# Expert items of a decoder block: the turned rows of the first half taken ahead of the weights' parts of the same step

### What does this kernel compute?

```python
def expert_block(args):
    xb, e = args
    gu = jnp.matmul(xb, w_up[e]) + b_up[e]
    g, u = gu[:, :D_FF], gu[:, D_FF:]
    g = jnp.minimum(g, SWIGLU_LIMIT)
    u = jnp.clip(u, -SWIGLU_LIMIT, SWIGLU_LIMIT)
    act = (u + 1.0) * (g * jax.nn.sigmoid(SWIGLU_ALPHA * g))
    return jnp.matmul(act, w_down[e]) + b_down[e]
```

### What does the change do?

In ScalarE's program the second sigmoid and the take of ACT0 stand ahead of `high(6)`; before, `high(6)` was first, then the sigmoid, the take and `high(7)`. In VectorE's program `glu(1)` and the take of ACT0 stand ahead of `low(6)`; before, `low(6)` was ahead of both. Every instruction is still executed, with the same operands and the same semaphores.

```diff
                             for s in range(SUBS):
-                                if s == 7:
-                                    take(ACT0, 4 * j + ACT0, hidT_hi, 0)
                                 if s == 9:
                                     take(ACT1, 4 * j + ACT1, hidT_hi, 1)
...
+                                if s == 6:
+                                    sigmoid(1)
+                                    take(ACT0, 4 * j + ACT0, hidT_hi, 0)
                                 if not (tail and s == 8):
                                     high(s)
-                                if s in (2, 6):
-                                    sigmoid(s // 4)
+                                if s == 2:
+                                    sigmoid(0)
...
                             low(5)
                             clamp_gate(1)
-                            low(6)
                             glu(1)
                             take(ACT0, 4 * j + ACT0, hidT_hi, hidT_lo, 0)
+                            low(6)
                             low(7)
```

### What did one profiled run look like?

One profiled execution on the slowest core, in us unless ns is written; L12 is line 12 of the kernel. 1 busy time (PEld: TensorE's weight loads), 2 busy tenths in 40 slices (PEclk: granted clock), 3 DMA queues, 4 the chain that ended last, 5 costly groups with the idle time before them and its releaser, 6 DMA issues.

```text
span 2575.0 us, 44401 instructions
## 1 busy us (share of the span) xinstructions
PE 2424.6 (94%) x15950; PEld 1871.3 (73%) x15951; DVE 1695.8 (66%) x2269; ACT 1278.7 (50%) x1589; POOL 284.4 (11%) x181
## 2 busy tenths in 40 slices
PE   4999999899987999699999999999999999999997
PEld 4878787666655788577777777777777777777775
DVE  5342400035678455779788786799979996778776
ACT  4232311135567033456566554567656665566555
POOL 1000000000000110011111111211111111211211
PEclk9899999858999999699999999999999999999998
DMA  6122221310001433478888877899879987788768
GB/s 206 47 76 87 63 89 45 124 68 19 26 25 67 151 117 112 140 283 310 277 297 298 284 278 250 280 383 353 303 270 389 351 293 271 265 314 296 268 229 282
DMA packets 236710, 533.36 MB, mean 207 GB/s; under 512 B 15259, under 2 KB 33979, under 8 KB 236507
## 3 DMA queue, kind: packets, MB, share of 16 engines
q1 hardware_dynamic: 195472, 455.83, 48.7%
q0 software_dynamic: 18352, 57.95, 8.8%
q10 hardware_dynamic: 22811, 18.58, 2.2%
HBM read 486.74 MB, written 45.57 MB: 207 GB/s over the span
## 4 chain that ended last, share of the span: by engine, by line
PE 35%; DVE 11%; issue 7%; ACT 2%; DMA 2%; DVEq 1%; ACTq 0%; POOL 0%; SPq 0%; POOLq 0%
PE psum L276 8%; PE psum L278 8%; PE psum L277 8%; PE psum L2092 5%; DVE wlo L1955 5%; DVE mlo L1955 2%; PE psum L2046 2%; DMA raw<-w_up_dram 2%; ACT mhi L1802 1%; PE psum L2069 1%; PE psum L2076 1%; DVE up_part L1970 1%; DVEq L1659 1%; DVE gate_part L1961 1%; DVE gate_part L1966 1%
## 5 line engine op out<-in xcount | busy, mean ns | idle before, releaser
L1955 DVE TENSOR_TENSOR wlo<-raw,whi 128x2048 fp32r<-128x2048 f32 x256 | 585.0, 2285 | 118.1 <-ACT whi L1802 116.1
L1802 ACT ACTIVATE whi<-raw 128x2048 fp32r<-128x2048 f32 x256 | 487.2, 1911 | 191.6 <-DMA raw<-w_up_dram 155.2
L1955 DVE TENSOR_TENSOR mlo<-mraw,mhi 128x2048 fp32r<-128x2048 f32 x128 | 292.5, 2285 | 63.5 <-ACT mhi L1802 63.5
L276 PE MATMUL psum<-whi,xT_hi 128*128 128x512 f32 x768 | 311.0, 405 | 0.0
L277 PE MATMUL psum<-wlo,xT_hi 128*128 128x512 f32 x768 | 305.0, 397 | 0.0
L278 PE MATMUL psum<-whi,xT_lo 128*128 128x512 f32 x768 | 304.8, 397 | 0.0
L1802 ACT ACTIVATE mhi<-mraw 128x2048 fp32r<-128x2048 f32 x128 | 241.5, 1913 | 22.9 <-DMA mraw<-w_down_dram 21.8
L276 PE MATMUL psum<-whi,hT_hi 128*128 128x512 f32 (+3 forms) x600 | 235.7, 393 | 1.2 <-PE psum L278 1.2
L277 PE MATMUL psum<-wlo,hT_hi 128*128 128x512 f32 (+3 forms) x600 | 233.4, 389 | 0.0
L278 PE MATMUL psum<-whi,hT_lo 128*128 128x512 f32 (+3 forms) x600 | 231.3, 386 | 0.0
L276 PEld LDWEIGHTS psum<-whi,xT_hi 128*128 128x128 f32 x768 | 145.3, 189 | 38.6 <-issue 8.3
(11 more groups left out here) (283 smaller groups left out, 4690.9 us busy)
## 6 DMA issues: line engine op xcount, KB each, us to landing
raw<-w_up_dram SPq DMA_DIRECT2D x196, 1024.0 KB, 7.3
mraw<-w_up_dram SPq DMA_DIRECT2D x66, 1024.0 KB, 8.4
raw<-w_down_dram SPq DMA_DIRECT2D x64, 1024.0 KB, 7.5
mraw<-w_down_dram SPq DMA_DIRECT2D x64, 1024.0 KB, 6.7
raw<-w_in_dram SPq DMA_DIRECT2D x16, 1024.0 KB, 6.4
gate_d<-stage ACTq DMA_DIRECT2D x32, 256.0 KB
side<-gate_d POOLq DMA_DIRECT2D x32, 256.0 KB, 3.0
xin<-x_dram POOLq DMA_DIRECT2D x8, 512.0 KB, 4.5
```

The source lines that it names most:

```text
L276: pe.matmul(dst, x_hi, w_hi, start=first, stop=False)
L1802: act.activation(mhi[m % MRING][:, :, :], mraw[m % MRING][:, :, :], ACT.Copy).then_inc(m_hi, 1)
L1955: dve.tensor_tensor(mlo[m % MRING][:, :, :], mraw[m % MRING][:, :, :], mhi[m % MRING][:, :, :].bitcast(f32), ALU.subtract).then_inc(m_lo, 1)
```

### What were the times without the change?

| | before |
|---|---|
| time, median of 3 runs | 2560.54 us (2557.24 to 2579.55) |
| the profiled execution: time, span | 2576.74 us, 2575.0 us |
| TensorE (PE) busy | 2424.6 us, 94% of the span |
| VectorE (DVE) busy | 1695.8 us, 66% |
| ScalarE (ACT) busy | 1278.7 us, 50% |
| chain of waits: PE, DVE, ACT, DMA | 35%, 11%, 2%, 2% |
| 1600 to 1800 us: PE, DVE, ACT busy of 200 us | 195.90, 167.13, 128.19 us |
| granted TensorE clock, mean of the span | 0.959 |

### What happened to the run time?

The kernel now needs 3.7% more time.

| | before | after |
|---|---|---|
| time, median | 2565.35 us (2557.24 to 2579.55, 4 runs) | 2660.15 us (2642.32 to 2676.58, 4 runs) |
| ratio, 95% interval | | 1.0367 [1.0295, 1.0439] |
| span of the profiled execution | 2575.0 us | 2660.4 us |
| VectorE, ScalarE busy | 1695.8, 1278.7 us | 1703.4, 1277.5 us |

The change made the kernel 3.7% slower, 95 us by the medians. VectorE and ScalarE did the same work. The page of the changed kernel shows the order of waits moved: the chain has more of VectorE and ScalarE and less of TensorE (before: PE 35%, DVE 11%, ACT 2%).

What follows compares the result with a forecast made beforehand. TensorE was taken to bound the expert loop, waiting for VectorE in the middle of an item. Tail items +29, nine others +18 and the other nine -4 summed to +43 us, 2604 us, range 2572 to 2635.

Steps and rivals of the forecast that it cites:

- the wait is moved, not removed: TensorE in the expert loop: the 30.0 us of first-half waits can go, but hidden rows behind low(6) and low(7) decide.
- ScalarE's slot: Behind ScalarE's first-half take, high(6) replaces high(7), delaying low(6), low(7) and hidden rows: 14 tail items +2.1 us, nine others +2.0.
- nine items at -0.5 us: Items with longer than average first-half waits: low(6) was late anyway, so each comes out at about -0.5 us.
- The way to the other side: Late weights held up low(6) in most items: 30.0 us of waits go, hidden rows no later, about 2535 us; faster 0.08.

### Why was the prediction right in direction and too small?

**The cause.** The kernel is 3.7% slower because the second half's hidden rows, for which TensorE waits ahead of turning (transposing) them, come 2.0 to 2.2 us later behind the first half's turn in each of the 32 items. Here `high(6)` and `low(6)` are ScalarE's and VectorE's parts of one step's weights, and `low(7)` is VectorE's of the next. VectorE now makes both `low(6)` and `low(7)` between its take of the first half and those rows, and `low(6)` waits there for `high(6)`, which ScalarE starts only behind its sigmoid and its take. In one item without a tail ScalarE sat idle for 6.03 us until VectorE had released the sigmoid; in one with a tail it sat idle for 3.46 us until TensorE's turn had released the take. With the hidden rows alone made late, by computing `low(7)` twice in the old order, the kernel took 2640.28 us against 2556.92 (ratio 1.033). The rest of the mechanism is the clock. TensorE's new idle time, 1.8 to 3.4 us, is followed by a step at the lower clock in 24 of 32 items. With matmuls put into the idle time, and the rows just as late, the clock stayed at 1.00 in all of them; the loop took 1528.3 us instead of 1569.1, and the kernel 2620.68 us instead of 2660.15.

**Right: the wait is moved, not removed.** The prediction said that the 30.0 us of waits for the first half are not the end of it, as the hidden rows still stand behind both splits. The wait for the first half fell to 11.0 us and that for the hidden rows rose from 7.8 to 93.7 us.

**Right: ScalarE's slot.** It said that high(6) takes the slot of high(7) behind ScalarE's take of the first half and low(6) waits for it, in both kinds of items, and put the delay at 2.0 us without a tail and 2.1 us with one. In the trace VectorE waits 1.00 us for it without a tail and 1.11 us with one, and the stretch between the two turns grew by 1.96 us in 11 items without a tail (7.5 to 9.5 us in ten of them) and by 2.00 us in the 14 tail items (7.70 to 9.70 us). With ScalarE's old order put back the kernel took 2590.29 us; with VectorE's old order put back instead it took 2686.97 us. The Trainium skill, "PSUM — Partial Sum Buffer", section "Engine vs sequencer instructions", calls the queues of ScalarE and VectorE strict FIFO. The trace agrees: ScalarE sat idle for 6.03 us ahead of the sigmoid, with high(6) behind it in its program.

**Wrong: nine items at -0.5 us.** The step took items with a long wait for the first half to have a late low(6) anyway, so that making it later would cost them nothing. There were seven, each behind a tail item, and not nine. Their low(6) was indeed late, but not by its own high part. In one of them, in the kernel before, high(6) was done at 1389.05 and low(6) began at 1389.87 with no idle time ahead of it. VectorE was behind as a whole. At the end of the tail item ahead it had waited for high parts, one of them late because ScalarE waited 2.68 us for its weights, and from 1371.17 on it had no idle time. In all seven its last wait ended 16.4 us ahead of the first half's turn, in ten of the eleven others 18.3 us ahead. No run tests what put it behind.

```profile
1365.54 1.92 ACT L1802 ACTIVATE whi<-raw 128x2048 fp32r<-128x2048 f32 x1 [2.68 <-DMA raw<-w_up_dram]
1367.49 2.29 DVE L1955 TENSOR_TENSOR wlo<-raw,whi 128x2048 fp32r<-128x2048 f32 x1 [2.31 <-ACT whi L1802]
1371.17 2.29 DVE L1955 TENSOR_TENSOR mlo<-mraw,mhi 128x2048 fp32r<-128x2048 f32 x1 [1.39 <-ACT mhi L1802]
...
1387.13 1.92 ACT L1802 ACTIVATE mhi<-mraw 128x2048 fp32r<-128x2048 f32 x1 [0.64 <-DMA mraw<-w_down_dram]
...
1389.87 2.28 DVE L1955 TENSOR_TENSOR mlo<-mraw,mhi 128x2048 fp32r<-128x2048 f32 x1
```

After the change that lateness reached high(6) too, since high(6) now stands behind the sigmoid, and the sigmoid waits for VectorE's clamp of the gate. The same item in the changed kernel:

```profile
1391.10 0.69 DVE L1962 TENSOR_SCALAR gate_part<-psum 128x512 f32<-128x512 f32 x1
1391.90 0.63 ACT L1807 ACTIVATE sigm<-gate_part 128x512 f32<-128x512 f32 x1 [3.60 <-DVE gate_part L1962]
1392.92 3.71 ACT L1802 ACTIVATE mhi<-mraw 128x2048 fp32r<-128x2048 f32 x2
```

So such an item's hidden rows came 1.96 us later, as in the others. The seven grew from 10.01 to 11.44 us turn to turn, +1.43 us. Four of them grew by about 1.95 us, and three, which had been at 10.6 to 10.8 us, by 0.7 to 0.9 us. In these three, and in no other item of the kernel before, the granted clock had fallen within step 8, the step between the two turns that takes the first half (0.50 to 0.71), which the change does away with. None gained. Turn to turn that makes 14 x 2.00 + 11 x 1.96 + 7 x 1.43 = 60 us instead of the 43 us forecast.

**Wrong: no term for the clock.** The sum counted the time that TensorE waits and nothing for what follows, though the trace of before had three falls of the clock behind its seven long waits. The mean granted clock of the loop was 0.99 before and 0.97 after, and the loop lost 41 us by it, as the run with matmuls in the wait shows. 60 and 41 us are 101 of the 103 us by which the loop grew. The range of 2572 to 2635 us missed 2660 by 25 us, less than this term.

**The way to the other side** supposed that late weights held up low(6) in most items, with the hidden rows no later than before. The rows were later in all 32 items, so it did not happen.

### What carries over to other kernels?

When an in-order engine's instruction is moved ahead, look at everything that now stands behind its wait, on that engine and on the ones fed by it, and follow it to the next thing that the bound engine needs: here a wait that was removed at one point came back at the next one with what was added. An instruction that used idle time of a lightly loaded engine is not free to move; its place in the idle time was the point. Behind an instruction that waits for another engine it takes on that engine's lateness as well. Count a new idle gap of TensorE with the step behind it as well, since that step may run at half the clock.

### What did the runs show of the hardware that was not expected?

The same wait costs very different sums. Behind waits of 2.80 to 2.84 us in the changed kernel the granted clock of step 9 was anything from 0.50 to 1.00 in different items, and step 9 with its turn took 4.83 us (1803.40 to 1808.23) in one and 6.03 us in the next. Even tail items with waits of 1.83 us had it at 0.50. In the kernel before, the clock fell behind the wait ahead of step 8 in three of the seven items with the long wait there (up to 2.5 us), and not in the other four. Per item with a low clock the changed kernel lost 1.7 us behind the second turn (41 us in 24).

The stages ahead of the expert loop, which no version changes, took 1071 to 1126 us up to the first turn of a half in the six profiled executions, with a granted clock of 0.95 and 0.90 at these ends. Those 55 us are as much as the executions of one kernel spread (2569 to 2627 us with VectorE's half alone); that they are the same thing is likely and not shown, since one execution of each kernel was profiled. First the kernel with ScalarE's half alone, then the one with VectorE's half alone (same columns as above):

```profile
0.00:1070.00 1070.00, 966.48 (x5475) 753.01 (x5477) 516.33 (x1176) 399.54 (x852) 39.75 (x73) 0.95 0.28 91
```

```profile
0.00:1126.00 1126.00, 1024.08 (x5478) 785.67 (x5480) 517.54 (x1177) 402.28 (x853) 39.74 (x73) 0.90 0.26 87
```

The instructions are the same; the clock is not. The second is the slowest of its kernel's four executions. That is why the experiments are read here by the loop and not by one span: the profiled span with VectorE's half alone, 2625.1 us, would make it look as dear as the change with matmuls in the wait.
